# A hybrid decoder trunk step on eight cores: first projections tile by tile, input weights issued sooner, the 32-row tile normalised last, and the norms of tiles 2 and 3 placed in the third block

## What was changed

The first norm goes through tiles 1, 2, 3, 4 and then 0, in other buffers. The low-rank part and the first three x projections of block 0 are computed 128 columns at a time, each after its tile's transpose. The eight parts of the input weights are issued two at a time after each of the first rstd steps. Tiles 1 to 3 stay in their buffers as the residual of output tiles 0 to 2: they are neither written to `h_d` nor read back. The output projection, residual and second norm of output tiles 2 and 3 go from block 1 to block 2. All transposes are evicted by ScalarE. The mean square of a GLA group is summed by ScalarE's accumulator in four pieces and no longer by a VectorE reduction. The sample rows' convolution taps are summed by GpSimd beforehand, and small sample matmuls of block 0 share PSUM banks.

```diff
+    XO = [1, 2, 3, 4, 0] + list(range(5, 17))
+    XIX = {t: i for i, t in enumerate(XO)}
+
     def xslot(t):
 
-        return (0, 1, 2, 3, 4)[t] if t < 5 else (0, 1, 4)[(t - 5) % 3] if t < 11 else (t - 11) % 2
+        return (0, 2, 3, 5, 1)[t] if t < 5 else (4, 1, 0)[(t - 5) % 3] if t < 13 else (t - 13) % 2
 
     def xtile(t):
 
         q = xslot(t)
-        s = (X[:, 0, :], X[:, 1, :], Rr[:, 0, :], Rr[:, 1, :], X4[:, 0, :])[q]
+        s = (X[:, 0, :], X[:, 1, :], Rr[:, 0, :], Rr[:, 1, :], X4[:, 0, :], R2[:, :])[q]
...
             for half in range(2):
                 e.dma_start(out=gla_s.rearrange("j h d v -> h d j v")[2 * hp + hl_, :, 8 * half:8 * half + 8, :],
                             in_=Sx(half)[64 * hl_:64 * hl_ + 64]).then_inc(*land("st_gs", "gs", hp, hl_, half))
-        for t in range(5):
-            spill_h(t)
-            if t < 2:
-                load_x(t_of(1, t))
-        load_x(t_of(1, 2))
+        spill_h(4)
+        load_x(5)
+        spill_h(0)
+        load_x(6)
+        load_x(7)
...
-        load_r(0)
         spill_h(8)
         load_x(11)
-        load_r(1)
-        load_r(2)
...
         w.wait_ge(*at("gw0"))
-        for t in range(5):
-            rstd(0, t)
-            if t >= 2:
-                load_win(t - 2)
-        load_win(3)
+        rstd(0, 0)
+        for i in range(4):
+            rstd(0, XO[i])
+            load_win(2 * i)
+            load_win(2 * i + 1)
+            if i == 1:
+                for g, src in enumerate((gaw, gxw)):
+                    for blk in range(2):
+                        e.dma_start(out=gw[64 * blk:64 * blk + 64, g::2, 64 * blk:64 * blk + 64],
+                                    in_=src.rearrange("(c b) k m -> b k c m", b=2)[blk]).then_inc(*land("ld_gw", "gw", g, blk))
         e.dma_start(out=tri[:], in_=tri_in).then_inc(*land("ld_tri", "tri"))
-        for g, src in enumerate((gaw, gxw)):
-            for blk in range(2):
-                e.dma_start(out=gw[64 * blk:64 * blk + 64, g::2, 64 * blk:64 * blk + 64],
-                            in_=src.rearrange("(c b) k m -> b k c m", b=2)[blk]).then_inc(*land("ld_gw", "gw", g, blk))
         e.memset(XL[:, :, 0:3], 0.0).then_inc(*up("pool_done", "xl0"))
+        w.wait_ge(*at("sct"))
+        w.wait_ge(*at("pvec"))
+        for j in range(3):
+            e.tensor_tensor(out=sct[:, :, j, :], in0=sct[:, :, j, :],
+                            in1=pvec[:, j:32:8].unsqueeze(2).to_broadcast([128, 4, NS]), op=ALU.mult).then_inc(
+                                *up("pool_done", "sw", j))
+        w.wait_ge(*at("sw", 1))
+        e.tensor_tensor(out=sct[:, :, 0, :], in0=sct[:, :, 0, :], in1=sct[:, :, 1, :], op=ALU.add).then_inc(
+            *up("pool_done", "sw01"))
+        w.wait_ge(*at("sw", 2))
+        w.wait_ge(*at("sw01"))
+        e.tensor_tensor(out=sct[:, :, 0, :], in0=sct[:, :, 0, :], in1=sct[:, :, 2, :], op=ALU.add).then_inc(
+            *up("pool_done", "sw012"))
         e.memset(qbd[:], 0.0).then_inc(*up("pool_done", "qbd0"))
-        for k in range(4, 8):
...
-            e.tensor_tensor(out=rms[:, g % 2, :], in0=ssq[:, g % 2, :], in1=nhalf[:, 0:1].to_broadcast([128, 4]), op=ALU.pow).then_inc(
+            e.tensor_tensor(out=rms[:, g % 2, :], in0=rms[:, g % 2, :], in1=nhalf[:, 0:1].to_broadcast([128, 4]), op=ALU.pow).then_inc(
...
@@ -681,6 +688,9 @@
                 rstd(1, 16)
             ub(n, 0)
             ub(n, 1)
+            if n == 2:
+                rstd(1, 2)
+                rstd(1, 3)
...
         w.wait_ge(*at("gbev", 7))
-        for t in range(5):
-            T(0, t)
+        def a_part(b, j):
+
+            cols = slice(512 + 128 * j, 640 + 128 * j)
+            for s in range(2):
+                for i in range(4):
+                    t = e.matmul(ps[32 * i:32 * i + 32, b, 128 * j:128 * j + 128], lhsT=wa[:, 2 * i + s, :],
+                                 rhs=hT[:, 2 * i + s, cols], start=(s == 0), stop=(s == 1))
+            if j == 3:
+                t.then_inc(*up("mm_done", "mm", "a", 0))
+
+        def xl_part(c, b, j):
+
+            cols = slice(512 + 128 * j, 640 + 128 * j)
+            for k in range(8):
+                t = e.matmul(ps[:, b, 128 * j:128 * j + 128], lhsT=wx[c][:, k, :], rhs=hT[:, k, cols], start=(k == 0),
+                             stop=(k == 7))
+            if j == 3:
+                t.then_inc(*up("mm_done", "mm", "xl", 0, c))
+
+        bT = [room("T", 0, t) for t in XO[:4]]
+        ba = room("a", 0)
+        bx = [room("xl", 0, c) for c in range(3)]
+        T(0, 1, bT[0])
+        w.wait_ge(*at("ev", "T", 0, 1))
+        w.wait_ge(*at("win", 0))
+        a_part(ba, 0)
+        xl_part(0, bx[0], 0)
+        T(0, 2, bT[1])
+        w.wait_ge(*at("ev", "T", 0, 2))
+        a_part(ba, 1)
+        xl_part(0, bx[0], 1)
+        w.wait_ge(*at("win", 1))
+        xl_part(1, bx[1], 0)
+        xl_part(1, bx[1], 1)
+        T(0, 3, bT[2])
+        w.wait_ge(*at("ev", "T", 0, 3))
+        a_part(ba, 2)
+        xl_part(0, bx[0], 2)
+        xl_part(1, bx[1], 2)
+        T(0, 4, bT[3])
+        w.wait_ge(*at("win", 2))
+        for j in range(3):
+            xl_part(2, bx[2], j)
+        w.wait_ge(*at("ev", "T", 0, 4))
+        a_part(ba, 3)
+        for c in range(3):
+            xl_part(c, bx[c], 3)
+        b3 = room("xl", 0, 3)
+        T(0, 0)
+        proj(wx[3], 0, 128, slot(1), ps[:, b3, :], "xl", 0, 3)
+        w.wait_ge(*at("alw", 3))
+        bas = room("as")
         for n in range(NB):
             nx = n < 3
-            for j in range(4):
-                w.wait_ge(*at("ev", "T", 0, t_of(n, j)))
-            if n == 0:
-                w.wait_ge(*at("ev", "T", 0, 0))
-                w.wait_ge(*at("win", 0))
-                w.wait_ge(*at("alw", 3))
             p = 4 * (n - 1)
             hc = slot(n + 1)
             small = slice(SM, SM + 32)
-            b = room("a", n)
-            lowrank(hc, b, 512, "a", n)
-            if n == 0:
-                b = room("as")
-                lowrank(small, b, 32, "as")
+            if n >= 1:
+                for j in range(4):
+                    w.wait_ge(*at("ev", "T", 0, t_of(n, j)))
+                b = room("a", n)
+                lowrank(hc, b, 512, "a", n)
+            else:
+                w.wait_ge(*at("ev", "T", 0, 0))
+                lowrank(small, bas, 32, "as")
+                bsm = room("sm")
+                for c in range(4):
+                    proj(wx[c], 0, 128, small, ps[:, bsm, 32 * c:32 * c + 32], "xls", c)
             for c in range(4):
-                if n == 0 and c >= 1:
-                    w.wait_ge(*at("win", min(c, 2)))
-                b = room("xl", n, c)
-                proj(wx[c], 0, 128, hc, ps[:, b, :], "xl", n, c)
-                if n == 0:
-                    b = room("xls", c)
-                    proj(wx[c], 0, 128, small, ps[:, b, 0:32], "xls", c)
+                if n >= 1:
+                    b = room("xl", n, c)
+                    proj(wx[c], 0, 128, hc, ps[:, b, :], "xl", n, c)
                 if c == 0:
...
                     zproj(n, 1)
-                if c == 2 and n >= 2:
+                if n == 2 and c < 2:
+                    wout(2 + c)
+                if n == 2 and c == 1:
+                    T(1, 1)
+                if c == 2 and n == 3:
                     T(1, p - 2)
             for hp in range(2):
...
                         proj(wt, 0, 128, small, ps[:, b, 0:32], nm + "s", hp)
-                if hp == 0 and n >= 2:
+                if n == 2 and hp == 0:
+                    T(1, 2)
+                if hp == 0 and n == 3:
                     T(1, p - 1)
             fill(n, "k")
...
                         T(0, t_of(n + 1, 1))
+                    if n >= 2:
+                        wout(p + 2)
                     if n >= 1:
-                        wout(p + 2)
                         T(1, p)
                     fill(n, "c1")
                 if i == 2:
                     yt(4 * n)
...
+                    if n >= 2:
                         wout(p + 3)
                     yt(4 * n + 1)
-            if n >= 1:
+            if n >= 2:
                 T(1, p + 1)
             if n == 0:
...
+        for t in XO[:4]:
             cast(0, t)
-            if on_act(0, t):
-                evT(0, t)
...
+            if g >= 2:
+                w.wait_ge(*at("ms", g - 2))
+            for h in range(4):
+                t = e.activation(out=osh[:, h, 0:128], in_=ps[:, M.bank("o", g), 128 * h:128 * h + 128], func=AF.Square,
+                                 scale=128.0 ** -0.5, accum_out=ssq[:, g % 2, h:h + 1])
+            t.then_inc(*up("act_done", "osq", g))
 
...
-            if n >= 2:
+            if n >= 1:
+                xl(n, 1)
+                zexp(n, 1)
+            if n == 3:
                 cast(1, p - 1)
             xl(n, 2)
+            if n == 0:
+                zexp(n, 1)
             if n >= 2:
...
         def mix(u):
             s, q, P, col = rtile(u)
```

(142 more changed lines are left out.)

83 lines of the change are left out of this document (25 added, 58 removed).

## What the kernel has to compute

```python
hp = _layer_norm(concat([meta, x_prompt], axis=1), ln_in_g, ln_in_b)   # 16 meta + 2048 tokens x 1024
hs = _layer_norm(x_sample, ln_in_g, ln_in_b)
# one layer, for h = hp and for h = hs
proj = einsum('btd,dc->btc', h, w_in)            # 2576 columns: x_lru g_lru q k v g_gla a_lr
u = conv_b + sum(full[:, j:j + T] * conv_w[j] for j in range(4))       # causal conv of x_lru
y_lru = rg_lru_scan(u, sigmoid gates of u) * gelu(g_lru)
log_a = log_sigmoid(a_lr @ al_w + al_b) / 16
o, state = gla_chunks(q, k, v, log_a)
o = o * rsqrt(mean(o * o, -1) + 1e-6) * gn_g
mix = concat([y_lru, o * silu(g_gla)], -1) @ w_out
h = _layer_norm(ALPHA * h + mix, ln1_g, ln1_b)
ffn = (silu(h @ wg) * (h @ wu)) @ wd             # 1024 -> 2816 -> 1024
h = _layer_norm(ALPHA * h + ffn, ln2_g, ln2_b)
```

## Where the time went without the edit

| what | value |
|---|---|
| time, median of 3 runs | 829.2 us (827.65 to 830.63) |
| time of the profiled execution | 830.64 us |
| span of its cores | 817.6 to 829.1 us |
| granted TensorE clock, mean, cores 0 to 7 | 0.971, 0.977, 0.971, 0.974, 0.971, 0.973, 0.972, 0.983 |
| TensorE busy over the span of the slowest core | 753.2 us, 91% |
| VectorE, ScalarE, GpSimd busy | 504.3, 319.7, 196.5 us |
| TensorE busy, 0 to 100 us | 56.8 us |
| TensorE busy, 100 to 340 us | 215.8 us |
| TensorE busy, 340 to 460 us | 120.0 us |
| TensorE busy, 460 to 829 us | 360.6 us |

### Its profile

The page is one execution under the profiler, slowest core; times in us unless marked ns, Lnnn a source line. Parts: engine busy times, 40 slices in busy tenths (PEclk is TensorE's granted clock), DMA queues, the critical chain, the costliest instruction groups (busy, mean ns, idle before and its releaser), DMA issues.

```text
span 829.1 us, 13127 instructions; the slowest of 8 cores (817.6 to 829.1 us)
## 1 busy us (share of the span) xinstructions
PE 753.2 (91%) x4404; PEld 394.7 (48%) x4404; DVE 504.3 (61%) x814; ACT 319.7 (39%) x563; POOL 196.5 (24%) x266
## 2 busy tenths in 40 slices
PE   2577598968899989999999999999999999999996
PEld 1333344534354444444455445756666644444442
DVE  8587979899965658952475575222222235667665
ACT  3558585767638338634633623211111100000000
POOL 5523522353133224220323211211100001011100
PEclk9999799899999999999999999999999999999998
DMA  6899660647388665454446842999954063233211
GB/s 174 186 168 169 181 179 6 179 96 160 98 191 192 116 149 122 127 131 83 103 99 125 176 138 75 216 182 189 193 93 75 3 228 106 102 103 131 76 61 67
DMA packets 49874, 108.81 MB, mean 131 GB/s; under 512 B 7432, under 2 KB 25608, under 8 KB 49296
## 3 DMA queue, kind: packets, MB, share of 16 engines
q0 software_dynamic: 11456, 39.59, 29.8%
q1 hardware_dynamic: 33024, 63.53, 24.7%
q10 hardware_dynamic: 5328, 4.85, 1.8%
HBM read 114.99 MB, written 32.61 MB: 178 GB/s over the span
## 4 chain that ended last, share of the span: by engine, by line
PE 72%; DMA 9%; DVE 8%; ACT 5%; issue 4%; POOL 1%; SPq 0%; DVEq 0%; ACTq 0%; POOLq 0%
PE ps L941 36%; PE ps L1128 18%; PE ps L766 5%; PE ps L813 4%; PE ps L779 3%; DMA h_d<-s_X 3%; DMA s_win<-w_in 3%; DMA s_wgu<-wgu 2%; PE ps L789 1%; DVE s_bst L1569 1%; PE ps L925 1%; DVE s_X L1617 1%; DVE s_X L1613 1%; DVE s_U L1660 1%; DMA s_hTf<-sg 1%
## 5 line engine op out<-in xcount | busy, mean ns | idle before, releaser
L941 PE MATMUL ps<-s_hT,s_wgu 128*128 128x512 bf16 (+3 forms) x1760 | 320.1, 342 | 7.1 <-DMA s_wgu<-wgu 5.9
L941 PEld LDWEIGHTS ps<-s_hT,s_wgu 128*128 128x128 bf16 x1760 | 172.8, 99 | 145.0 <-issue 17.3
L1128 PE MATMUL ps<-s_wd,s_gT 128*128 128x512 bf16 x704 | 152.3, 379 | 1.0 <-DVE s_gT L1814 1.0
L1387 ACT ACTIVATE s_stmp<-ps 128x512 f32<-128x512 f32 (+3 forms) x110 | 56.6, 514 | 156.3 <-PE ps L941 146.6
L1814 DVE TENSOR_TENSOR s_gT<-s_stmp,ps 128x346 bf16<-128x346 f32 (+3 forms) x73 | 38.8, 532 | 126.0 <-PE ps L941 124.7
L1128 PEld LDWEIGHTS ps<-s_wd,s_gT 128*128 128x128 bf16 x704 | 68.7, 98 | 84.2 <-issue 1.6
L766 PE MATMUL ps<-s_hT,s_win 128*128 128x512 bf16 (+1 forms) x448 | 95.1, 368 | 3.9 <-DMA s_win<-w_in 3.9
L630 POOL DMA_DIRECT2D s_wgu<-wgu x50 | 28.3, 565 | 197.0 <-PE ps L941 140.7
L1814 DVE TENSOR_TENSOR s_gst<-s_stmp,ps 128x512 bf16<-128x512 f32 x37 | 25.3, 685 | 80.4 <-ACT s_stmp L1387 38.6
L766 PEld LDWEIGHTS ps<-s_hT,s_win 128*128 128x128 bf16 x448 | 40.5, 102 | 53.0 <-issue 15.3
L779 PE MATMUL ps<-s_win,s_hT 128*128 128x512 bf16 x256 | 62.1, 393 | 1.5 <-ACT s_gt L1283 1.3
(11 more groups left out here) (184 smaller groups left out, 914.3 us busy)
## 6 DMA issues: line engine op xcount, KB each, us to landing
s_wgu<-wgu POOLq DMA_DIRECT2D x50, 512.0 KB, 7.9
s_dres<-h_d SPq DMA_DIRECT2D x16, 512.0 KB, 3.8
y_p<-s_dres SPq DMA_DIRECT2D x32, 256.0 KB, 2.2
s_X<-xp SPq DMA_DIRECT2D x14, 512.0 KB, 4.7
h_d<-s_X SPq DMA_DIRECT2D x14, 512.0 KB, 5.0
h_d<-s_Rr SPq DMA_DIRECT2D x14, 512.0 KB, 5.7
s_Rr<-h_d SPq DMA_DIRECT2D x12, 512.0 KB, 4.4
s_wd<-wd POOLq DMA_DIRECT2D x11, 512.0 KB, 15.2
```

What stands on the lines that cost most here:

```text
L941: m = e.matmul(ps[:, b, 0:N], lhsT=wgu[:, x, g, k, :], rhs=hT[:, k, c0:c0 + N], start=(k == 0), stop=(k == 7))
L1128: t = e.matmul(ps[0:P, b, :], lhsT=gT[:, f, c0:c0 + P], rhs=wd[:, f, 512 * half:512 * half + 512], start=(f == 0), stop=(f == NF - 1))
L1387: e.activation(out=stmp[:, 0:N], in_=ps[:, M.bank("gu", f, t, 0), 0:N], func=AF.Silu).then_inc(*up("act_done", "ev", "gu", f, t, 0))
```

## A guess before measuring

TensorE was taken to bound the kernel from about 340 us to the end, with holes before that. The terms 5 + 3.9 + 4 + 4 - 3, about 14 us, took 829.2 to 815 us, range 806 to 825.

## Timing with the edit

Run time went up by 1.1%.

The changed kernel is slower. Its times are 836.5, 838.18, 841.33 and 895.55 us against a median of 828.68 us for the kernel before on the same chip. Executions in which the cores of a die show a lower granted clock and a longer span (here that of 895.55 us) are left out of every comparison in this document. The ratio is 1.011 with a 95% interval of 1.0071 to 1.015, about 9 us. The forecast of 815 us, and its range, were wrong.

The account below looks back on a forecast made before the run.

Parts of the forecast that it names:

- the norms leave the second block, VectorE is relieved there, and 4 us of TensorE's idle time come back: 140 to 220 us: VectorE busy 74.5 of 80 us, TensorE idle 11.6; moving norms out and row sums to ScalarE gains 4.
- the third block takes them at a price of 2 us: Third block: two projections and two norms come ahead of its gates; 2 us charged for stops there.
- The forecast's own window: The stretch from 140 to 220 us, where the prediction read VectorE's and TensorE's load and expected 4 us.
- the opening gives 5 us by projections between the transposes, 3.9 us by a weight wait that goes, and 4 us by lighter transfers: Opening to 100 us: projections start before all transposes end, 5 us; weight wait at 52.62 us gone, 3.9; lighter DMA, 4.
- with lighter DMA, 4 us of TensorE's idle time from 80 to 100 us come back: 80 to 100 us: TensorE idles 11.9 of 20 us behind spills and state loads; 4 us expected back.
- squares in four pieces cost 1 us: Mean squares of the groups, taken in four pieces on ScalarE: 1 us charged.
- The case for slower: Moved norms delay convolutions that the third block's gates await; opening gains nothing; 4 us lost, 833 us; chance of slower 0.06.
- Its other half: Opening: it stays bound by the last tile's norm and the same transfers, so nothing is gained early.
- what is saved before 340 us comes through to the end: From about 340 us the later work is a full TensorE queue that starts sooner, so earlier savings reach the end.

## Review

### Why the prediction was wrong

The kernel became slower by a factor of 1.011, from 828.7 us to about 838 (836.5 to 841.3), where 815 us had been forecast. **The cause is the move of two tiles' output projection and norm from the second into the third block.** With that move alone undone the changed kernel takes 820.9 and 823.7 us; the move alone, put into the kernel before, makes it 844.05 us. It costs 15 to 16 us. The rest of the change gains about 6.

- *Step: the norms leave the second block, VectorE is relieved there, and 4 us of TensorE's idle time come back.* This step failed. From the kernel with the move undone to the changed one, the second block got 3.7 us shorter, though 7.9 us of TensorE work left it, and TensorE's idle time there rose from 12.4 to 15.1 us. The two projections had been what TensorE did while it waited for the recurrence. On core 2 the waits for the output tiles, the decayed state and the gate evictions were 1.1, 1.6 and 1.4 us with the move undone; with the move they are 5.2, 2.8 and 2.6 us.
- *Step: the third block takes them at a price of 2 us.* This is the term that decided. The third block grew by 20.5 us against the kernel with the move undone, 7.9 of them the moved work. What counts is its head. The first FFN unit there needs tiles 0 to 3. Without the move the last of their norms ends 6.5 us after the block's start, with it 37.8 us after. TensorE stood 8.35 us before the transpose of tile 2 and 3.61 us before that unit, which came 43.8 us after the block's start, against 24.6 us without the move. In this head VectorE is busy 35.2 us (core 2) against 23.4 (core 0, without the move), 11.8 us more, of which residual, statistics and scaling of the two tiles are 2 x 5.3 us; it is also idle 8.6 us against 1.2.
- The forecast's own window showed that there was no room. It had read 140 to 220 us of the slowest core as the second block, but on that core the third block begins at 198.67. From there to 220 us VectorE was already busy 20.1 of 21.3 us and TensorE 20.3, before anything was moved in.
- The places of the two transposes and of one eviction are not the cause. With the transpose of tile 2 behind the last q and k projections the kernel took 835.04 us; with both transposes still later and tile 3's eviction ahead of the tanh pieces it took 835.05 us, and the wait moved to tile 3 (6.52 us), whose norm VectorE ended at 225.5. In both, VectorE works without a gap for over 20 us up to that norm. Whether another order in VectorE's own queue, or the moved projections behind the x projections in TensorE's, would give more back is open.
- *The clock.* This was not in the sum. The granted clock of TensorE, mean of the cores, is 0.894 in the second and 0.943 in the third block, against 0.917 and 0.984 without the move. Over both blocks TensorE is busy 3.9 us longer with the move, for the same work, and idle 12.9 us longer, which makes up the 16.8 us. After the 3.61 us stop the clock is 0.55 of full speed, that is mostly the lower level of 1.2 GHz, and 16 matmuls of an FFN unit take 6.31 us; the next such unit, at 1.00, takes 3.62 us (core 2; the last three figures of the row are granted clock, DMA share and GB/s):

```profile
234.10:240.20 6.10, 6.10 (x16) 2.16 (x17) 3.89 (x6) 0.60 (x1) 0.00 (x0) 0.55 0.69 217
```

The Trainium skill (TensorE: Matmul & The Clock Gate, "What's actually happening") says that the clock gate follows how busy the engine has recently been; the rows agree, as TensorE was busy 1.0 of the 5.6 us ahead of the slow unit (228.54 to 234.10).
- *Step: the opening gives 5 us by projections between the transposes, 3.9 us by a weight wait that goes, and 4 us by lighter transfers.* The direction was right and the size three times too large: the second block starts 3.8 us sooner (108.2 against 112.0). TensorE idles 5.7 us less ahead of it and is busy 1.9 us longer. The projections between the transposes did start sooner, the first one at 17.8 us and not at 33.6 (core 2). The 3.9 us of weight wait were one core's: the mean of eight was 1.5 us, and it did not go, but is 2.1 us now, at the first projection. When two input tiles were loaded still sooner, it was 4.9 us or more on every core, and the kernel took 822.56 us, no better.
- *Step: with lighter DMA, 4 us of TensorE's idle time from 80 to 100 us come back (the second 4 of that sum).* Its longest stop there is the same before and after, 4.69 or 4.70 us on all eight cores, and it ends with an eviction by ScalarE. On core 2, before and after:

```profile
85.44 1.01 PE L789 MATMUL ps<-s_identb,s_hb 128*128 128x128 bf16 x8 [4.69 <-ACT s_sgs L1481]
...
84.78 1.01 PE L800 MATMUL ps<-s_identb,s_hb 128*128 128x128 bf16 x8 [4.70 <-ACT s_sgs L1570]
```

VectorE was busy 19.79 of the 20 us from 80 to 100 before (slowest core), and lighter transfers left this stop as it was.
- *Step: squares in four pieces cost 1 us.* They are rather a small gain: with the squares put back, on top of the undone move, the kernel took 824.5 us, about 2 us more than with them, which is near the noise.
- *The case for slower* named the right place, norms delaying the head of the third block, but priced it at 4 us instead of 16; the forecast left 0.13 for anything but faster. Its other half, an opening that gains nothing, did not come.
- *Step: what is saved before 340 us comes through to the end.* This held, and so did the loss: the stretch after the third block is 502.8 us in both.

### What to carry to other kernels

Before moving work off a busy block, look for what it covers: here 7.9 us of TensorE work that stood between the waits of a recurrence saved only 3.7 us when it left, and cost its full time and more elsewhere. In the block that receives it, do not read the mean load; list what the engines do from the block's start to the first instruction that now depends on the moved work, on the engine that serves the chain, and compare that with what TensorE can do meanwhile. Read a wait on every core before it goes into a sum; the slowest core's can be its own. When a stop is put down to an odd tile, look in that engine's own timeline for what it was waiting for.

### What was not expected of the hardware

A stop cost more than its length: after the one of 3.61 us the same 16 matmuls of 128x512 took 6.31 us at a granted clock of 0.55, and 3.62 us at 1.00. The length of the stop alone does not decide it. In the kernel before, this unit followed a stop of 1.17 us on all cores and took 5.30 us on seven of them; with the move undone it followed a stop of 1.17 us too and took 3.61 us on all eight. On ScalarE a square of 128x128 with its accumulator takes two records, 0.28 us and 0.21 us on average, which overlap: the four pieces of a group occupy it for 1.1 us where the one square took 0.6. They spare VectorE a reduction of 0.68 us, where an addition of 0.16 us remains.
